# First halves of four value chunks ahead of the later half of x, on a trunk kernel of eight cores

### What is the reference?

```python
def rms_norm(x, gain):
    y = x * lax.rsqrt(jnp.mean(x * x, axis=-1, keepdims=True) + EPS)
    return y * gain

def sgu_mixer(h, w_in, v_gain, w_s, b_s, w_out):
    z = jax.nn.gelu(h @ w_in, approximate=False)     # h: 512 x 1024, w_in: 1024 x 4096
    u, v = jnp.split(z, 2, axis=-1)
    v = rms_norm(v, v_gain).reshape(B, nc, CHUNK, SGU_GROUPS, SGU_GROUP_DIM)
    s = jnp.einsum('gts,bcsgd->bctgd', jnp.tril(w_s), v) + b_s.T[:, :, None]
    return (u * s.reshape(B, S, SGU_WIDTH)) @ w_out
...
    h = h + sgu_mixer(rms_norm(h, mix_norm[0]), ...)
    h = h + conv_glu_ffn(rms_norm(h, ffn_norm[0]), ...)
    h = h + swa_mixer(rms_norm(h, mix_norm[1]), ...)
    h = h + conv_glu_ffn(rms_norm(h, ffn_norm[1]), ...)
```

### What does the change do?

The first halves of chunks 0 to 3, in place of 0 and 1, are loaded ahead of `x_rest`; those of chunks 0 and 1 are now issued from ScalarE's queue, before its other work, and the other two from SyncE's behind `x_first`. ScalarE and VectorE split chunk 0's first half before the slices of x. TensorE goes through the first halves of tiles 0 to 3 and then through their second halves. The norm's sums come ahead of tile 4 (before: tile 3), in another PSUM bank, their spread inside tile 5 (before: tile 4), and the tiles are turned one or more tiles later. In the loop over tiles, both splitting engines call `advance` with one chunk less. Places of the small tables, of the squares and of the table of lines move with it.

```diff
--- before.py
+++ after.py
@@ -87,9 +87,10 @@
 OUT_BANKS, DN_BANKS = (1, 5, 6, 7), (6, 7, 4, 5)
 PAIR_BANKS = (2, 4, 0)
 
-V_BANKS = (0, 1, 5, 6, 4) + tuple((g + 1) % 2 for g in range(5, GROUPS))
+SUMS_0 = 2
+V_BANKS = (0, 1, 5, 6, 4, 7) + tuple((g + 1) % 2 for g in range(6, GROUPS))
 WARM = 20
-HEADS_FIRST = 2
+HEADS_FIRST = 4
 TURNED_BANKS = ((2, 3), (5, 6))
 
 FIRST_ADDS = 3
@@ -423,7 +424,7 @@
                 sp.dma_start(raw(c), stream[c]).then_inc(raw_landed[slot], 16)
 
             sp.dma_start(first[:, 0:PC_CONV + KT // 2 * XW], x_first).then_inc(x_landed[0], 16)
-            for c in range(HEADS_FIRST):
+            for c in range(2, HEADS_FIRST):
                 sp.dma_start(raw(c)[:, head], stream[c][:, head]).then_inc(head_landed[c], 16)
             sp.dma_start(h[:, KT // 2:, :], x_rest).then_inc(x_landed[1], 16)
             for c in range(HEADS_FIRST):
@@ -657,25 +658,31 @@
                 cols_ = slice(0, XW) if n == 0 else win
                 act.activation(hn_h[:, d, cols_], h[:, d, cols_], ACT.Copy, scale=gain(at + d)).then_inc(hn_hi, 1)
 
+            for c in range(2):
+                act.dma_start(raw(c)[:, head], stream[c][:, head]).then_inc(head_landed[c], 16)
             act.wait_ge(consts_ready, 1)
             act.activation(half_neg[:], ones[:, 0:HEADS], ACT.Copy, scale=-0.5).then_inc(powers_ready, 1)
             def square(d):
                 act.activation(squares[d], h[:, d, :], ACT.Square).then_inc(x_squared, 1)
 
+            head_of(0)
             act.wait_ge(x_landed[0], 16)
             for d in range(4):
                 spread_hi(0, d, PC_MIX)
-            for c in range(HEADS_FIRST):
+            for c in range(1, HEADS_FIRST):
                 head_of(c)
-            for d in range(4):
-                square(d)
+                square(c - 1)
+            square(3)
             act.wait_ge(x_landed[1], 16)
             for d in range(4, KT):
                 spread_hi(0, d, PC_MIX)
                 if d % 2 == 1:
                     rest_of(d // 2 - 2)
-            advance(3 - AHEAD)
-            for d in range(4, KT):
+            square(4)
+            rest_of(2)
+            square(5)
+            rest_of(3)
+            for d in range(6, KT):
                 square(d)
             advance(2)
 
@@ -697,14 +704,14 @@
                 act.activation(part, part, ACT.Copy, scale=r_v[:, t:t + 1]).then_inc(v_rooted, 1)
 
             for g in range(GROUPS):
-                advance(C_V + g + 1)
+                advance(C_V + g)
                 act.wait_ge(v_scaled, g + 1)
                 if g >= 2:
                     act.wait_ge(v_turned, g - 1)
                 act.activation(sg_g[:, g % 2, :], sg_v[:, g % 2, :], ACT.Gelu).then_inc(v_gelu, 1)
-                if g % 4 == 1 and g > 1:
+                if g % 4 == 2 and g > 2:
                     square_values(g // 4 - 1)
-                if g == 9:
+                if g == 11:
                     act.wait_ge(lines_ready, 1)
                     act.dma_start(lines, line_sb[:].unsqueeze(1).broadcast_to([HEADS, NQ, LINE]))\
                         .then_inc(lines_stored, 16)
@@ -958,7 +965,7 @@
             def means(n):
                 t = len(NORM_TILES[n])
                 dve.wait_ge(stats_summed, n + 1)
-                dve.tensor_scalar(mean[:, n, 0:t], ps[:, SUMS, 0:t], 1.0 / D_MODEL, EPS, ALU.mult, ALU.add)\
+                dve.tensor_scalar(mean[:, n, 0:t], ps[:, SUMS if n else SUMS_0, 0:t], 1.0 / D_MODEL, EPS, ALU.mult, ALU.add)\
                     .then_inc(mean_ready, 1)
 
             rows_made = [0]
@@ -967,7 +974,7 @@
                 w = NORM_ROWS[n][-1][2]
                 rows_made[0] += 1
                 dve.wait_ge(row_spread, rows_made[0])
-                dve.tensor_copy(r_row[:, 0:w], ps[:, SUMS, 0:w]).then_inc(row_ready, 1)
+                dve.tensor_copy(r_row[:, 0:w], ps[:, SUMS if n else SUMS_0, 0:w]).then_inc(row_ready, 1)
                 dve.wait_ge(row_ready, rows_made[0])
 
             def add_halves(m, a_base):
@@ -978,17 +985,19 @@
                 dve.wait_ge(half_added, a_base + m + 1)
                 dve.tensor_tensor(x, ps[:, bank, WIN:2 * WIN], x, ALU.add).then_inc(out_free, 1)
 
+            head_of(0)
             dve.wait_ge(x_landed[0], 16)
             for d in range(4):
                 spread_lo(0, d, PC_MIX)
-            for c in range(HEADS_FIRST):
+            for c in range(1, HEADS_FIRST):
                 head_of(c)
             dve.wait_ge(x_landed[1], 16)
             for d in range(4, KT):
                 spread_lo(0, d, PC_MIX)
                 if d % 2 == 1:
                     rest_of(d // 2 - 2)
-            advance(3 - AHEAD)
+            for c in range(2, HEADS_FIRST):
+                rest_of(c)
 
             for i in range(1, 4):
                 dve.wait_ge(x_squared, 4 + i + 1)
@@ -999,7 +1008,7 @@
             dve.wait_ge(sq_added, FIRST_ADDS)
             dve.wait_ge(sq_joined, 3)
             dve.tensor_tensor(sq_sum[:], sq_sum[:], squares[4], ALU.add).then_inc(sq_joined, 1)
-            advance(4 - AHEAD)
+            advance(0)
             means(0)
             advance(1)
             row(0)
@@ -1024,15 +1033,15 @@
                 dve.tensor_copy(v_tail[:, g, :], sg_g[:, g % 2, 2 * P:XW]).then_inc(tail_kept, 1)
 
             for g in range(GROUPS):
-                advance(C_V + g)
+                advance(C_V + g - 1)
                 dve.wait_ge(chunk_used, C_V + g + 1)
                 if g >= 2:
                     dve.wait_ge(v_gelu, g - 1)
                     keep_tail(g - 2)
                 dve.tensor_tensor(sg_v[:, g % 2, :], ps[:, V_BANKS[g], 0:XW], r_row[:], ALU.mult).then_inc(v_scaled, 1)
-                if g == 5:
+                if g == 8:
                     small_tables()
-                if g % 4 == 1 and g > 1:
+                if g % 4 == 2 and g > 2:
                     place_values(g // 4 - 1)
             advance(C_U + 1)
 
@@ -1370,7 +1379,7 @@
                 else:
                     pe.wait_ge(sq_added, FIRST_ADDS + KT * n)
                 for t, at in enumerate(NORM_TILES[n]):
-                    m = pe.matmul(ps[:, SUMS, t:t + 1], sq_sum[:, at:at + P], ones[:, 0:1], start=True, stop=True)
+                    m = pe.matmul(ps[:, SUMS if n else SUMS_0, t:t + 1], sq_sum[:, at:at + P], ones[:, 0:1], start=True, stop=True)
                 m.then_inc(stats_summed, 1)
 
             def spread(n):
@@ -1378,7 +1387,7 @@
                 pe.wait_ge(consts_ready, 4)
                 pe.wait_ge(r_ready, n + 1)
                 for t, lo, hi, at in NORM_ROWS[n]:
-                    m = pe.matmul(ps[:, SUMS, lo:hi], r_col[:, n, t:t + 1].broadcast_to([P, P]), ident[:, at:at + hi - lo],
+                    m = pe.matmul(ps[:, SUMS if n else SUMS_0, lo:hi], r_col[:, n, t:t + 1].broadcast_to([P, P]), ident[:, at:at + hi - lo],
                                   start=True, stop=True)
                 m.then_inc(row_spread, 1)
 
@@ -1449,9 +1458,9 @@
                     pe.wait_ge(head_lo, g + 1)
                 else:
                     pe.wait_ge(lo_split, c + 1)
-                if ks.start == 0 and g >= 5:
-
-                    pe.wait_ge(v_scaled, g - 4 if g < 7 else g - 1)
+                if ks.start == 0 and g >= 6:
+
+                    pe.wait_ge(v_scaled, 2 if g < 8 else g - 1)
                 for k in ks:
                     if g == 0:
                         pe.wait_ge(hn_lo, k + 1)
@@ -1468,7 +1477,7 @@
                 pe.wait_ge(v_gelu, g + 1)
                 if g == 4:
 
-                    pe.wait_ge(lines_ready, 1)
+                    pe.wait_ge(v_scaled, 4)
                 if g % 4 == 0 and j >= 2:
 
                     pe.wait_ge(v_placed, 2 * (j - 1))
@@ -1484,24 +1493,30 @@
                 for g in range(HEADS_FIRST):
                     value_tile(g, part)
             for g in range(HEADS_FIRST, GROUPS):
-                if g == 3:
+                if g == HEADS_FIRST:
                     sums(0)
+                if g == 5:
+                    value_tile(g, range(2))
+                    spread(0)
+                    value_tile(g, range(2, KT))
+                    turn_values(0)
+                    continue
                 value_tile(g, range(KT // 2))
-                if g == 4:
-                    spread(0)
-                if g == 5:
+                if g == 6:
+                    turn_values(1)
+                if g == 7:
+                    turn_values(4)
+                value_tile(g, range(KT // 2, KT))
+                if g == 6:
                     turn_values(2)
-                value_tile(g, range(KT // 2, KT))
-                if g == 5:
+                    turn_values(3)
+                if g == 7:
 
                     pe.wait_ge(rel_landed, 16 * 3)
-                    pe.wait_ge(row_ready, 1)
+                    pe.wait_ge(v_scaled, 6)
                     pe.matmul(ps[0:HEADS, SUMS, 0:LINE], rel_sb[:], onehot_sb[:], start=True, stop=True)\
```

(5 more changed lines are left out.)

### What does the profiler show before the change?

The page is one execution under the profiler, slowest core; times in us unless marked ns, Lnnn a source line. Parts: engine busy times, 40 slices in busy tenths (PEclk is TensorE's granted clock), DMA queues, the critical chain, the costliest instruction groups (busy, mean ns, idle before and its releaser), DMA issues. The chain is left out here.

```text
span 456.7 us, 7920 instructions; the slowest of 8 cores (454.0 to 456.7 us)
## 1 busy us (share of the span) xinstructions
PE 445.8 (98%) x2828; PEld 379.6 (83%) x2828; DVE 382.7 (84%) x643; ACT 307.6 (67%) x536; POOL 196.5 (43%) x219
## 2 busy tenths in 40 slices
PE   8899999999999999999999999999999999999996
PEld 8899999999999899999999999995655455554653
DVE  2877888897576999999999997768887788879995
ACT  5676578765444788878867664545772978778853
POOL 1415806666043113645644633227400266767720
PEclk9999999999999999999999999999999999999999
DMA  8999998661998897767667777747728889999991
GB/s 210 319 312 335 347 282 227 196 186 48 292 292 249 252 302 230 230 214 229 200 216 215 211 248 219 227 154 249 247 81 292 263 287 338 335 339 304 335 327 56
DMA packets 33534, 112.98 MB, mean 247 GB/s; under 512 B 3597, under 2 KB 6205, under 8 KB 33495
## 3 DMA queue, kind: packets, MB, share of 16 engines
q1 hardware_dynamic: 31120, 110.38, 76.8%
q10 hardware_dynamic: 2247, 2.05, 1.5%
q0 software_dynamic: 128, 0.05, 0.1%
HBM read 111.02 MB, written 1.45 MB: 246 GB/s over the span
## 5 line engine op out<-in xcount | busy, mean ns | idle before, releaser
L933 DVE TENSOR_TENSOR w_l<-raw_a,w_h 128x1024 fp32r<-128x1024 f32 x125 | 156.0, 1267 | 20.0 <-ACT w_h L641 19.7
L1363 PE MATMUL ps<-hn_s,w_h 128*128 128x392 f32 x480 | 141.9, 366 | 1.0 <-DVE w_l L933 1.0
L641 ACT ACTIVATE w_h<-raw_a 128x1024 fp32r<-128x1024 f32 x125 | 128.6, 1050 | 14.5 <-DMA raw_a<-stream 12.7
L1364 PE MATMUL ps<-hn_s,w_l 128*128 128x196 f32 x480 | 121.1, 252 | 0.0
L1364 PEld LDWEIGHTS ps<-hn_s,w_l 128*128 128x128 f32 x480 | 91.7, 191 | 0.0
L1363 PEld LDWEIGHTS ps<-hn_s,w_h 128*128 128x128 f32 x480 | 90.1, 188 | 1.1 <-DVE w_l L933 1.0
L1363 PE MATMUL ps<-act_s,w_h 128*128 128x392 f32 x304 | 88.8, 364 | 0.0
L1364 PE MATMUL ps<-act_s,w_l 128*128 128x196 f32 x304 | 76.7, 252 | 0.0
L933 DVE TENSOR_TENSOR w_l<-raw_b,w_h 128x1024 fp32r<-128x1024 f32 x54 | 67.0, 1266 | 10.1 <-ACT w_h L641 10.0
L641 ACT ACTIVATE w_h<-raw_b 128x1024 fp32r<-128x1024 f32 x54 | 54.8, 1049 | 8.1 <-DMA raw_b<-stream 8.0
L1364 PEld LDWEIGHTS ps<-act_s,w_l 128*128 128x128 f32 x304 | 58.1, 191 | 0.0
(11 more groups left out here) (192 smaller groups left out, 771.6 us busy)
## 6 DMA issues: line engine op xcount, KB each, us to landing
raw_a<-stream SPq DMA_DIRECT2D x134, 512.0 KB, 6.8
raw_b<-stream SPq DMA_DIRECT2D x64, 512.0 KB, 7.1
mix_w<-ws_t SPq DMA_DIRECT2D x4, 520.0 KB, 12.1
mix_b<-b_s SPq DMA_DIRECT2D x4, 392.0 KB, 12.8
rel_lines<-line_sb ACTq DMA_DIRECT2D x1, 1138.5 KB, 19.6
raw_a<-stream SPq DMA_DIRECT2D x4, 256.0 KB, 8.5
bias<-rel_lines ACTq DMA_DIRECT2D x1, 845.2 KB
first<-x_first SPq DMA_DIRECT2D x1, 544.0 KB, 3.7
```

Of the source, the lines that this page charges most:

```text
L641: act.activation(halves(c)[0], raw(c), ACT.Copy).then_inc(hi_split, 1)
L933: dve.tensor_tensor(halves(c)[1], raw(c), halves(c)[0].bitcast(F32), ALU.subtract)\
L1363: pe.matmul(both, stat_h, mov, start=start, stop=False)
L1364: return pe.matmul(both[:, 0], stat_l, mov_h, start=False, stop=stop)
```

### How fast was the old version?

| | |
|---|---|
| median of 3 runs | 458.33 us (458.13 to 459.93) |
| the profiled execution | 458.63 us, span of its slowest core 456.7 us |
| cores | 454.0 to 456.7 us, all at a granted clock of 1.000 |
| busy, share of the span | PE 98%, PEld 83%, DVE 84%, ACT 67%, POOL 43% |
| DMA | 112.98 MB, mean 247 GB/s |
| PE's waits of the whole kernel | L1460 for DVE L947 1.7 us, L1482 for POOL 1.1, L1363 for DVE L933 1.0, L1441 for DVE L933 0.8, L1381 for POOL L485 0.4, L1460 for DVE L942 0.3, the others at most 0.8 each |
| DMA at 5 to 10 us | busy share 0.91, 199 GB/s |
| DMA at 10 to 15 us | busy share 1.04, 345 GB/s |

### What happened to the run time?

The kernel now needs 1.2% more time.

The kernel became slower: 1.0117 times the time before (95% interval 1.0092 to 1.0143), from a median of 458.23 us to runs of 463.02, 463.07 and 465.11 us. A fourth run, disturbed by a clock that fell on one whole die, is left out of the ratio.

A forecast was written before the change was run, and what follows sets the result against it. The prediction took TensorE to set the time in the changed stage, short of data only at the start. From 458.3 us it took 1.2 us won and added 0.5 us for a new stop: 457.6 us, between 456.0 and 459.2.

The forecast's parts named there:

- Behind this stage nothing changes, and a shift of TensorE should reach the end.: After the changed stage: no further change was expected, so TensorE's net shift there should carry through to the kernel's end.
- What TensorE could win: At the start: stops of 0.27 and 1.68 us, 2.0 us together, nearly all winnable; 1.2 us entered the sum.
- the short stop: At the start: TensorE's 0.27 us wait for the second chunk's first half, expected to go.
- x's later half lands up to 2.2 us later: Start transfers: two more first halves, 0.5 MB, stand ahead, delaying later data up to 2.2 us, less the second queue's saving.
- the start at 8.48 us stays: TensorE's start, when the warming matmuls end, was to remain at 8.48 us.
- A stop of some 0.5 us for the split of chunk 6: At tile 6: VectorE's split ends about 3.1 us after the row copy begins, TensorE arrives after about 2.4 us.
- The strongest way to slower: At the start: slow transfers last through four first halves, x's later half comes 4 us later; with the late split, 459.6 us.

### Why was the prediction wrong?

The forecast was 457.6 us with a range up to 459.2 us; the kernel took 463 to 465 us. The main cause of the loss is a pair of edits behind the start. ScalarE stores the table of lines (1.1 MB) after value tile 11 in place of 9, and both splitting engines run one chunk less ahead, so that the load of chunk 21 is issued behind that store. That load then takes 14.9 us to land, against 11.5 us from an earlier issue before. VectorE waits for it with the split of chunk 21, and a small product that stands behind this split in its order comes too late. TensorE stops for that product for 3.4 us (2.9 to 3.5 us over the cores), ahead of the third u tile, and runs at half clock behind the stop. With only these two edits in the kernel before, it took 1.0099 times as long (1.0 of the 1.2% lost); with the store alone put back in the changed kernel 1.0001, with the splits alone put back 1.0039, and in neither is there a stop at the third u tile.

- **"Behind this stage nothing changes, and a shift of TensorE should reach the end."** This is the step that failed. The stage was read for TensorE's own waits and for chunk 6, and not for what ScalarE's store does to the stream eight tiles later. The first matmul of the next stage did come 1.1 us earlier (61.81 for 62.94 us, mean of the cores), but two tiles later TensorE was 2.7 us late, and 4.8 us late at the last matmul of that form in the layer.
- **What TensorE could win: 2.0 us of stops at the start, of which about 1.2 would be won.** The 1.2 is not what the working before it gives: 2.0 us less a stop of 1 to 1.8 us that was to remain is 0.2 to 1.0 us, and the short stop was already in the 2.0. In the trace of the changed kernel the stage did end 1.1 us earlier, as forecast. That was in part luck, as the gain was not steady: with the store alone put back, the first u matmul came at 61.6 to 65.7 us, mean 62.84, which is no better than before. The two stops of at most 1.7 us in the kernel before had become one of up to 2.3 us, and on the slowest core of that run the clock fell with it (0.57 at 10 to 15 us). The metric is the slowest of eight cores, and I reasoned from one.
- **x's later half lands up to 2.2 us later, and the start at 8.48 us stays.** The later half landed 8.6 to 9.7 us after its issue, against 7.1 to 8.8 us before: 9.2 for 7.75 us in the mean, some 1.4 us later. Not foreseen was that x's first half would also be later, 4.9 to 6.6 for 3.7 to 5.2 us, since two first halves now move beside it from the other queue; with these moved back behind it, it landed in 4.2 to 5.3 us again. So the start did not quite stay: in five of eight cores the first real matmul now waited 0.5 to 1.6 us for the slices of x's first half. It came at 8.65 us in the mean of the cores, against 8.51 us before, and at 8.83 us with the store alone put back.
- **A stop of some 0.5 us for the split of chunk 6.** Right in place and size: 0.7 us in every core, and gone when the splits were put back. The same edit was priced only there. Its larger effect, that each later load is issued a tile later, was not carried forward.
- **The strongest way to slower, 459.6 us through slow first transfers**, was not what happened. The clock had no place in the sum either: from 70 to 75 us the granted clock was 0.50 to 0.66 in the mean in all eight cores, and by an estimate from these windows that cost most of the 2.1 us lost behind the stop.

What is not settled: why a late store holds the stream and an early one doesn't. In the changed kernel the load issued next behind it took 14.4 to 15.0 us in all eight cores; in the kernel before it took 10.8 to 12.8 us, and the stream ran on. One thing differs in the traces: how much of the stream was under way when the store was issued. The load issued just ahead of the store took 12.6 to 14.9 us to land in the kernel before and 5.8 to 8.4 us in the changed one. Over all kernels it was 10.6 us or more wherever the store came after tile 9, and 9.7 us or less wherever it came after tile 11. Whether that decides was not tested. Also open is how much of the missing gain of the new start is due to the later turns, which were not tried alone; with the new start the waits for banks (0.5 to 1.6 us in each core with both edits put back) appear only where the splits run as far ahead as before.

### What carries over to other kernels?

A reordering that pays in its own stage must be followed to every transfer that it displaces in time: list which loads are issued just behind a large store of small pieces, and when each is needed. Slack has to be counted together: here a late store cost nothing (1.0004) and a shorter lead in the changed kernel with the early store nothing either (1.0001), but the two used the same reserve, and together they cost 1%. And where an engine serves two purposes in order, here VectorE with splits far ahead and a small product needed at once, the small one should be tried first; that order was not run here.

### What did the runs show of the hardware?

- A store of 1.1 MB in pieces of about 1 KB moved no more than 0.1 MB in a microsecond and could take nearly all of the DMA with it. In the changed kernel it had 81.3% of the 16 engines' time from 56 to 64 us and the stream 3.9%, at 115 GB/s in all; issued at 44.9 us, in the kernel before, it had 21.0% and the stream 71.4%, at 313 GB/s. Worked out from these shares and the packet counts (754 and 580), one of its packets by estimate held an engine for 0.14 us in the first case and for 0.05 us in the second: the high share is slower packets, not more data. The Trainium skill, DMA: Bandwidth & Descriptors, in Queues, rings and completion order, says that each DMA engine takes turns between the queue rows it has work for, packet by packet. The kernel before looks like that. In the changed one the loads were issued and hardly moved (34 packets in 8 us); whether their work had reached the engines no run here shows.
- Loads that take 0.33 us to issue took longer to issue in that stretch, as the timeline of SyncE's queue in the changed kernel shows (start us, time of the issue in us). With the early store, too, single issues took up to 2.6 us in some cores.

```profile
52.77 0.33 SPq L424 DMA_DIRECT2D raw_a<-stream  x1
55.17 2.06 SPq L424 DMA_DIRECT2D raw_a<-stream  x1
57.56 3.87 SPq L424 DMA_DIRECT2D raw_a<-stream  x1
```

- A single stop of 2.0 to 3.5 us was often, not always, followed by a stretch at the lower clock, 1.2 in place of 2.4 GHz. All eight cores of the changed kernel lost clock behind their stops of 2.9 to 3.5 us (0.50 to 0.66 from 70 to 75 us). In the kernel before with the late store and the late splits, a core that stood 2.0 us fell to 0.50 and one that stood 2.6 us stayed at 1.00. In the changed kernel with the splits alone put back, one that stood 2.7 us at the start stayed at 1.00 as well. So the length of a stop did not decide alone.
